# An FP32 encoder layer with a fine-grained MoE: expert rows stored in conditional pieces of 32 slots over a row buffer that is filled with zeros beforehand

## What was changed

Before the MoE, `out_rows` is filled with zeros: a first fill writes one eighteenth of it from a zeroed SBUF tile, and 17 more copy that block inside DRAM, 2.9 MB each. ScalarE's queue issues them, two in each of the four query tiles' scores and one at every second softmax unit of mixer a. Each MoE tile's 128 rows are then stored as four pieces of 32 slots, each with a condition: a piece is written only where the tile's token count, loaded into a register of ScalarE, is above the piece's first slot. The counts come from five more small matmuls and, for the more-tiles, four more. The gathers at the end wait for four times as many stores' semaphore counts.

```diff
--- before.py
+++ after.py
@@ -36,6 +36,8 @@
 ALL_ROUNDS = NT // 8
 H_FIRST = 2
 MORE_TILE = ALL_ROUNDS - FIRST_ROUNDS + 1
+PIECE = 32
+N_FILLS = 18
 N_TURNS = 10 + 10 + 10 + 6
 ROUTED_SCALE = 2.5
 EPS = 1e-6
@@ -342,6 +344,8 @@
         more_at = la("more_at", [N_EXPERTS, 4])
         more_sel = la("more_sel", [N_EXPERTS, 4, N_MORE])
         more_expert = la("more_expert", [1, 2, N_MORE], I32)
+        tile_count = la("tile_count", [1, N_EXPERTS + N_MORE], I32)
+        over_count = la("over_count", [N_EXPERTS, 4])
         y_slot = la("y_slot", [P, 5, TOP_K])
         y_index = la("y_index", [P, 5, TOP_K], U32)
         y_gate = la("y_gate", [P, 5, TOP_K])
@@ -411,6 +415,7 @@
         over_ready, more_full, more_taken, sel_ready = (
             sem("over_ready"), sem("more_full"), sem("more_taken"), sem("sel_ready"))
         more_spread, more_ready, more_expert_ready = sem("more_spread"), sem("more_ready"), sem("more_expert_ready")
+        count_ready, zeros_ready, filled = sem("count_ready"), sem("zeros_ready"), sem("filled")
         y_index_ready, y_gate_ready = sem("y_index_ready"), sem("y_gate_ready")
         h_rows_out, x_cleared = sem("h_rows_out"), sem("x_cleared")
         gu_in = [sem(f"gu_in{i}") for i in range(3)]
@@ -908,7 +913,7 @@
             for i, (t, j) in enumerate(YS):
                 n = tokens(t)[1]
                 for half in range(2):
-                    pool.wait_ge(out_rows_in[half], 16 * len(range(half, N_TILES - j, 2)))
+                    pool.wait_ge(out_rows_in[half], 16 * SLOTS // PIECE * len(range(half, N_TILES - j, 2)))
                 if i >= N_GOT:
                     pool.wait_ge(got_used, i - N_GOT + 1)
                 nc.gpsimd.indirect_dma_start(
@@ -978,6 +983,25 @@
             modulated(hf, 0, 0, 0, range(4, KD - 2))
             split_high(1)
             modulated(hf, 0, 0, 0, range(KD - 2, KD))
+
+            zeros = log_ms[:, 0:512]
+            fill_halves = (N_EXPERTS + N_MORE) * SLOTS * 2 // N_FILLS
+            first_fill = out_rows.rearrange("r (h c) -> (r h) c", h=2)[0:fill_halves, :]\
+                .rearrange("(p r) c -> p r c", p=P)
+            fills = out_rows.rearrange("(f a) c -> f (a c)", f=N_FILLS).rearrange("f (a c) -> f a c", a=64)
+            n_fill = 0
+
+            def fill():
+
+                nonlocal n_fill
+                if n_fill == 0:
+                    act.wait_ge(zeros_ready, 1)
+                    act.dma_start(first_fill, zeros.unsqueeze(1).broadcast_to([P, fill_halves // P, 512])).then_inc(filled, 16)
+                else:
+                    if n_fill == 1:
+                        act.wait_ge(filled, 16)
+                    act.dma_start(fills[n_fill], fills[0]).then_inc(filled, 16)
+                n_fill += 1
 
             def evacuate_projection(n):
                 name, j = TILES[n]
@@ -1054,6 +1078,8 @@
                     n, m = keys(t), score_no[step]
                     rows = tokens(t)[1]
                     qk.wait_full(act, step)
+                    if h % 4 == 3:
+                        fill()
                     if m >= 2:
                         act.wait_ge(score_ready, m - 1)
                     qk.take(nc.scalar.activation(bias[0:rows, m % 2, 0:n], score_bank[qk.bank(step)][0:rows, 0:n],
@@ -1061,6 +1087,8 @@
                 elif kind == "max":
                     g, h, t = key
                     rows, n, u = tokens(t)[1], keys(t), unit_no[key]
+                    if g == "a" and u % 2 and n_fill < N_FILLS:
+                        fill()
                     for m in range(2 if g == "c" else 1):
                         qk.wait_taken(act, key + (m,))
                         w = p_work[0:rows, 2 * (u % 3) + m, 0:n]
@@ -1099,6 +1127,8 @@
                     nc.scalar.activation(c_sq, o_t[:, MIX["c"] + key[0], :], ACT.Square).then_inc(c_squared, 1)
                 elif kind == "root":
                     i = key[0]
+                    if i == 0:
+                        act.wait_ge(filled, 16 * N_FILLS)
                     act.wait_ge(rstd_ready, 1 + i)
                     act.wait_ge(means_full, 2 + i)
                     step = ("means", i)
@@ -1204,11 +1234,20 @@
                 for c in range(2):
                     act.wait_ge(down_full, 2 * n + c + 1)
                     if c == 0 and n >= 2:
-                        act.wait_ge(out_rows_in[n % 2], 16 * (n // 2))
+                        act.wait_ge(out_rows_in[n % 2], 16 * SLOTS // PIECE * (n // 2))
                     nc.scalar.copy(out_stage[:, n % 2, 512 * c:512 * c + 512], bank[4 + 2 * (n % 2) + c][:, :])\
                         .then_inc(out_taken, 1)
                 act.wait_ge(out_taken, 2 * n + 2)
-                act.dma_start(out_rows[SLOTS * n:SLOTS * n + SLOTS, :], out_stage[:, n % 2, :]).then_inc(out_rows_in[n % 2], 16)
+                o = n
+                if n == 0:
+                    act.wait_ge(count_ready, 1)
+                if o == N_EXPERTS:
+                    act.wait_ge(count_ready, 2)
+                count = act.value_load(tile_count[0:1, o:o + 1], min_val=0, max_val=NT)
+                for i in range(SLOTS // PIECE):
+                    c0 = PIECE * i
+                    act.dma_start(out_rows[SLOTS * o + c0:SLOTS * o + c0 + PIECE, :], out_stage[c0:c0 + PIECE, n % 2, :],
+                                  cond=count > c0).then_inc(out_rows_in[n % 2], 16)
 
             for n in range(N_TILES + 1):
                 if n < N_TILES:
@@ -1609,7 +1648,10 @@
             ins.then_inc(place_full, 1)
             for t in range(5):
                 n = tokens(t)[1]
-                ins = mm(bank[3][0:N_EXPERTS, 0:1], chosen[0:n, t, :], ones[0:n, 0:1], start=(t == 0), stop=(t == 4))
+                mm(bank[3][0:N_EXPERTS, 0:1], chosen[0:n, t, :], ones[0:n, 0:1], start=(t == 0), stop=(t == 4))
+            for t in range(5):
+                n = tokens(t)[1]
+                ins = mm(bank[3][0:1, 320:320 + N_EXPERTS], ones[0:n, 0:1], chosen[0:n, t, :], start=(t == 0), stop=(t == 4))
             ins.then_inc(more_full, 1)
             for t in range(5):
                 c0, n = tokens(t)
@@ -1661,6 +1703,8 @@
                             ins = mm(to, lists[:, c:c + 32], more_sel[:, q, :], start=(q == 0), stop=(q == 3))
                 ins.then_inc(more_spread, 1)
                 for q in range(4):
+                    mm(bank[3][0:1, 448:448 + N_MORE], over_count[:, q:q + 1], more_sel[:, q, :], start=(q == 0), stop=(q == 3))
+                for q in range(4):
                     ins = mm(bank[3][0:1, 384:384 + N_MORE], expert_key[:, :], more_sel[:, q, :], start=(q == 0), stop=(q == 3))
                 ins.then_inc(more_spread, 1)
 
@@ -1778,6 +1822,7 @@
                 if kind == "norm":
                     if t == 0:
                         dve.wait_ge(rstd_ready, 1)
+                        v.memset(log_ms[:, 0:512], 0.0).then_inc(zeros_ready, 1)
                     else:
                         split_low(dve, v, 0)
                     normed(o_t, hf, 0, range(t, 4 if t == 0 else KD + 1))
@@ -2054,6 +2099,9 @@
             def count_over():
 
                 dve.wait_ge(more_full, 1)
+                v.tensor_copy(tile_count[:, 0:N_EXPERTS], bank[3][0:1, 320:320 + N_EXPERTS]).then_inc(count_ready, 1)
+                for q in range(4):
+                    v.tensor_scalar(over_count[:, q:q + 1], bank[3][0:N_EXPERTS, 0:1], -SLOTS * (q + 1.0), None, ALU.add)
                 for q in range(4):
                     ins = v.tensor_scalar(over[:, q:q + 1], bank[3][0:N_EXPERTS, 0:1], SLOTS * (q + 1.0), None, ALU.is_gt)
                 chain(ins)
@@ -2135,6 +2183,7 @@
                 v.tensor_scalar(more_expert[:, 0, :], found, float(N_EXPERTS), N_EXPERTS - 1.0, ALU.add, ALU.min)\
                     .then_inc(more_expert_ready, 1)
                 v.tensor_scalar(more_expert[:, 1, :], found, 0.0, None, ALU.is_lt).then_inc(more_expert_ready, 1)
+                v.tensor_copy(tile_count[:, N_EXPERTS:], bank[3][0:1, 448:448 + N_MORE]).then_inc(count_ready, 1)
 
             n_summed = 0
```

## What the kernel has to compute

```python
def _moe(h, l, w_router, b_router, w_e_gate, w_e_up, w_e_down, w_s_gate, w_s_up, w_s_down):
    t = h.reshape(-1, shp[-1])
    s = jax.nn.sigmoid((t @ w_router[l]).astype(jnp.float32))
    _, sel = lax.top_k(s + b_router[l].astype(jnp.float32), TOP_K)      # TOP_K = 8, N_EXPERTS = 64
    g = jnp.take_along_axis(s, sel, axis=-1)
    g = g / jnp.sum(g, axis=-1, keepdims=True) * ROUTED_SCALE
    gates = jnp.sum(jax.nn.one_hot(sel, N_EXPERTS, dtype=jnp.float32) * g[..., None], axis=1).astype(t.dtype)
    out = (jax.nn.silu(t @ w_s_gate[l]) * (t @ w_s_up[l])) @ w_s_down[l]
    ...
        a = jnp.einsum('nd,edf->nef', t, w_e_gate[l, es])
        u = jnp.einsum('nd,edf->nef', t, w_e_up[l, es])
        hid = jax.nn.silu(a) * u * gates[:, es, None]
        out = out + jnp.einsum('nef,efd->nd', hid, w_e_down[l, es])
```

## Baseline

| | |
|---|---|
| time, median of 3 runs | 1414.65 us (1407.23 to 1419.07) |
| profiled execution, its own time | 1421.49 us |
| its span in the profile | 1419.8 us |
| busy: TensorE, VectorE, GpSimd, ScalarE | 83%, 46%, 43%, 31% |
| granted TensorE clock, mean | 0.92 of full speed |
| moved by DMA | 275.08 MB, of which the stores to `out_rows` are 99 x 512 KB |

### Its profile

How to read it: one execution, slowest core, us unless ns; L and a number is a source line. 1 busy time by engine, 2 the same in 40 slices (tenths; PEclk the granted TensorE clock), 3 DMA queues, 4 the chain that set the end, 5 groups by cost and what they waited for, 6 DMA issues and landing times.

```text
span 1419.8 us, 20838 instructions
## 1 busy us (share of the span) xinstructions
PE 1176.3 (83%) x7378; PEld 918.4 (65%) x7378; DVE 652.2 (46%) x1445; ACT 437.8 (31%) x970; POOL 614.0 (43%) x673
## 2 busy tenths in 40 slices
PE   5699998989898888987788888889888898888800
PEld 2598886867645557985567666767666676666600
DVE  3518861323354773566256644444441222222488
ACT  1633332333454673374022122122221222221211
POOL 3133333332202530002655656656554566565672
PEclk8799999998999899988799999999998999999955
DMA  7632337445100003412599999999997995222794
GB/s 277 193 90 77 87 114 256 138 129 165 47 1 1 16 1 103 138 68 65 162 353 337 360 361 333 343 339 356 375 363 277 358 313 195 76 92 73 221 332 165
DMA packets 133062, 275.08 MB, mean 194 GB/s; under 512 B 25916, under 2 KB 66040, under 8 KB 132704
## 3 DMA queue, kind: packets, MB, share of 16 engines
q1 hardware_dynamic: 90736, 169.66, 35.5%
q0 software_dynamic: 27968, 52.18, 11.3%
q10 hardware_dynamic: 14256, 51.91, 9.1%
HBM read 280.50 MB, written 63.85 MB: 243 GB/s over the span
## 4 chain that ended last, share of the span: by engine, by line
PE 60%; DVE 10%; another core or an unknown queue 10%; issue 8%; ACT 5%; DMA 4%; POOL 1%; ACTq 0%; DVEq 0%; SPq 0%; POOLq 0%
PE bank L1680 18%; PE bank L1691 8%; PE bank L1239 6%; PE bank L1241 5%; PE bank L1240 5%; PE bank L1365 3%; PE bank L1441 2%; DVE acc L2150 2%; DVE x_t L2044 2%; PE bank L1265 1%; DMA w_stage<-in_w_ada 1%; PE bank L1485 1%; ACT hf L961 1%; ACT out_stage L1208 1%
## 5 line engine op out<-in xcount | busy, mean ns | idle before, releaser
L1680 PEld LDWEIGHTS bank<-x_t,w_gu 128*128 128x128 f32 x3168 | 393.7, 201 | 148.8 <-issue 124.1
L1680 PE MATMUL bank<-x_t,w_gu 128*128 128x128 f32 x3168 | 412.5, 287 | 82.0 <-issue 51.3
L893 POOL DMA_INDIRECT x_slots<-h_rows,x_index x256 | 255.4, 998 | 234.3 <-DVE x_t L2044 93.2
L2052 DVE TENSOR_TENSOR hid<-sg,bank 128x128 f32<-128x128 f32 x99 | 28.5, 288 | 403.4 <-remote 202.9
L1208 ACT COPY out_stage<-bank 128x512 f32<-128x512 f32 x198 | 112.4, 587 | 308.0 <-remote 167.7
L1691 PE MATMUL bank<-w_d,hid 128*128 128x512 f32 x396 | 195.6, 608 | 11.6 <-issue 9.1
L1239 PE MATMUL bank<-h_hi,w_hi 128*128 128x288 f32 x608 | 184.7, 304 | 4.7 <-DVE h_lo L1749 1.9
L1240 PE MATMUL bank<-h_lo,w_hi 128*128 128x288 f32 x608 | 181.0, 298 | 0.0
L1241 PE MATMUL bank<-h_hi,w_lo 128*128 128x288 f32 x608 | 180.7, 297 | 0.0
L893 POOL DMA_INDIRECT x_slots<-h_rows,more_index x140 | 139.6, 997 | 89.5 <-DVE x_t L2044 51.7
L572 POOL TENSOR_TENSOR w_lo<-w_stage,w_hi 128x1024 fp32r<-128x1024 f32 x31 | 74.5, 2403 | 137.1 <-ACT w_hi L953 136.9
(11 more groups left out here) (315 smaller groups left out, 1426.3 us busy)
## 6 DMA issues: line engine op xcount, KB each, us to landing
w_gu<-in_w_e_gate SPq DMA_DIRECT2D x99, 512.0 KB
w_gu<-in_w_e_up SPq DMA_DIRECT2D x99, 512.0 KB
w_d<-in_w_e_down SPq DMA_DIRECT2D x99, 512.0 KB
out_rows<-out_stage ACTq DMA_DIRECT2D x99, 512.0 KB
w_stage<-in_w_ada SPq DMA_DIRECT2D x48, 512.0 KB, 5.9
w_stage<-in_w_in SPq DMA_DIRECT2D x29, 512.0 KB, 3.9
w_stage<-in_w_out SPq DMA_DIRECT2D x8, 512.0 KB, 4.1
x_slots<-h_rows,x_index POOLq DMA_INDIRECT x256
```

Of the source, the lines that this page charges most:

```text
L893: nc.gpsimd.indirect_dma_start(x_slots[:, n % 3, QUARTER * g:QUARTER * g + QUARTER], None, quarters, bass.IndirectOffsetOnAxis(ap=index[:, ...
L1680: ins = mm(to, w_gu[:, s, m, k, :], x[:, :, k, :], start=(k == 0), stop=(k == KD - 1))
```

## On the chip

Change in run time: +5.0%.

The changed kernel takes 1487.53 us (median of 10 runs, 1480.0 to 1493.66) against 1414.54 us for the kernel before (10 runs, 1407.23 to 1424.4): a ratio of 1.0504, 95% interval 1.0472 to 1.0536. It is 73 us slower. The profiled execution has a span of 1490.3 us where the one of before had 1419.8.

The account below looks back on a forecast made before the run. TensorE was taken to set the MoE's pace, with DMA close behind. From 1414.65 us, 10 saved on loaded experts' stores, 0 on more-tiles, and 4 lost to fills gave about 1408 us; range 1378 to 1436.

Parts of the forecast that it names:

- I allow 4 us of lost time for all fills.: Mixer a: fills delay weight blocks, the four staging buffers hide only a part; 4 us added for all fills.
- the sum: Softmax units of mixer a: 140 GB/s already moving plus 290 for a fill, together 430, above the MoE's 350.
- 10 us for two units: Softmax units of mixer a: guessed duration of two units, in which one 2.9 MB fill adds 290 GB/s.
- The strongest way to the other side.: Scores and softmax units of a: weight loads wait whole fills, four 8 us stalls, about 1436 us; slower given 0.25.
- only what TensorE waits for comes back: Loaded experts: 11 MB fewer stores, 31 us of DMA time; a third, 10 us, comes back.
- The 28 MB of stores that were forecast to go: MoE: 11 MB less among loaded experts and 17 MB, nearly all 35 stores, of the more-tiles.
- That DMA does not set the pace: MoE: TensorE sets the pace, 6.67 us a tile loaded or empty; removing more-tile stores gains 0.
- has room: MoE tiles: ScalarE, 20% busy, takes a register load and four conditional issues per tile; no time charged.

## Afterwards

### Why the prediction was wrong

**The measured outcome and its main cause.** The change made the kernel 73 us slower (1487.53 against 1414.54 us). About 50 us of it come from the fills that write zeros to the row buffer while the scores and softmax units of mixer a (the first of three attention mixers) run, next to projections that wait for weight blocks from the same DMA engines. With the fills kept and the stores put back to one plain 512 KB copy, the kernel took 1468.45 us, 51 more than before, and the first MoE multiplication started at 731.5 us, where it was 681.2 before. With the same fills issued among mixers b and c, it started at 677.6 us. So it is the place of the fills, not their bytes. The other 20 us arose in the MoE, where each tile's store became four conditional ones.

**"I allow 4 us of lost time for all fills."** This is the term that failed: it measured 50 us. The forecast had most of the mechanism and even the sum (140 GB/s of loads and 290 of fills are above the 350 that DMA reaches), and then charged 4 us for it, with no row behind that figure. In the trace DMA stood at 0.94 to 1.00 from 280 to 400 us; the longest landing of a weight block went from 11.5 to 37.8 us; TensorE was busy 20.55 us of the 40 from 360 to 400. The forecast took 10 us for two units, a guess without a row. The last units of mixer a are far shorter: the last two fills were issued 2.7 us apart and a fill needs 12.9 us to land, so a queue built up just where the projections of mixer c needed their blocks.

A part of the 50 us was in no term of the forecast: the second fill copies what the first one wrote, and ScalarE waits in its own instruction stream until the first has landed. That kept it idle for 8.96 us among the scores, and its steps, 5.8 us later than in the kernel before ahead of this wait, were 14.5 us later behind it. That leaves about 41 us for the late weight blocks, as the remainder; no run took the two apart, since in the run with the fills among mixers b and c both are gone.

The Trainium skill, "DMA: Bandwidth & Descriptors", section "Issuing engines are not separate DMA queues", says that copies started by different engines run on the same 16 DMA engines and interleave. The trace agrees: the fills go out on ScalarE's queue, the loads on SyncE's, and the loads' median landing went from 4.4 to 6.4 us. The same page of the Trainium skill, section "Queues, rings and completion order", says that a DMA engine takes turns between queues packet by packet, by which shorter pieces of a copy might give the loads more turns. The trace agrees with the turns: from 370 to 390 us the loads and the fills moved 167 packets each, the loads' of 512 bytes and the fills' mostly of 45,056 bytes, about 2 us apiece, so the loads got on by 0.09 MB in 20 us. That shorter pieces help, no run shows: in the one that wrote the copies in pieces of 4 KB the DMA queue still carried the same 1088 packets of 45,056 bytes, and the longest landing was 38.6 us instead of 37.8.

**"The strongest way to the other side."** It was nearly this mechanism, with 1436 us: four stalls of 8 us, each load waiting for one whole fill. Its size was too small, and a load does not wait for one fill: at the end of mixer a a block took 35.3 us from issue to landing, until four fills were through, two of them issued behind it. The stall there kept ScalarE idle for 17.06 us, and the loads ended 101 us of idle time in all, 38 before (summed over the engines that read them, TensorE's matmuls and weight loads counted apart).

**"... only what TensorE waits for comes back": a third of the saved DMA time, 10 us.** The 28 MB of stores that were forecast to go did go (51.9 to 23.1 MB), and DMA eased from 354 to 306 GB/s among the loaded experts. No gain can be seen: 50 tiles after the first took 353.7 us after the change and 341.0 before (starts of the multiplication), and the empty tiles, whose DMA fell from 0.23 busy to 0.02, went from 15 to 14 in 100 us. That DMA does not set the pace held; the third that should come back did not.

**ScalarE, 20% busy, "has room" for a register load and four conditional issues per tile.** The forecast put this at nothing, and it failed for 20 us, the time by which the MoE's 99 tiles grew (668.5 to 688.4 us): with the stores whole again and the fills kept, they took 665.1 us. Issuing is not counted as busy. From copies to SiLU ScalarE took 2.08 us in a tile where it had 0.46. TensorE was idle for 14 us more in these tiles, and busy 5.7 us longer at a mean granted clock of 0.92 instead of 0.95 of full speed; why the clock was lower there, no run shows. What makes the pieces cost is only half settled. One conditional store per tile took 672.3 us; four conditional ones, with the fills out of the way in both, 703.3 us. So it is the number of conditional issues, not the load of the count; issue and condition were not told apart. All three kernels with one store per tile took 665 to 672 us for the tiles, all four with four conditional ones 688 to 703. Four plain stores without fills, load and condition took 678.9 us for the tiles and made the kernel 14 us slower, which is no more than the spread: a kernel that issued the same work as the changed one took 1504.55 us instead of 1487.53. And it is not their place ahead of the SiLU, though the trace suggests that: issued behind it, the same four took 700.4 us. What the multiplication then waits for has no name in the profile and stays open, as does why the same MoE code took 688.4, 696.7 and 703.3 us in three programs.

### What to carry to other kernels

A free-looking bulk copy is priced by who else needs the DMA engines in the stretch where it is issued: look up the busy share and the deadline of the loads there, at the shortest step of the loop that issues it, not at the mean. Move it to a stretch without loads (here 52 MB delayed nothing beside softmax work without weights). Look at the packet sizes of both: here small loads took turns with large pieces, packet for packet. And look at the packets again after such a copy has been reshaped, or the experiment may have changed nothing. A copy that must wait for another makes its issuing engine wait, with all the work behind it. Cutting one store into several conditional ones saves bytes; here the DMA was not what the tiles waited for, so nothing came back and the extra conditional issues were the price.

### What the runs showed of the hardware

Copies inside DRAM ran at 332 GB/s with the DMA engines 1.00 busy (counted once for a byte that is read and written), close to the 354 GB/s of the loads among the experts. Loads and fills that were under way together moved packet for packet: 167 each from 370 to 390 us of the changed kernel, of 512 and mostly of 45,056 bytes. On ScalarE a register load took 278 ns and the compare for one condition 144 ns (medians). A conditional issue took 326 ns at the median where the piece was written (the 180 issues above 200 ns; the bytes moved are those of 176 pieces) and 90 ns where it was skipped (the other 216). A plain issue of 32 rows took 443 ns and one of 128 rows 326 ns (medians): more rows in one issue cost ScalarE no more.
